# All TensorE products as 128 by 128 tiles, and merged blocks turned with queries and keys, in an attention and retention layer on eight cores

## Chip, cores and metric

The kernel runs as one launch on the eight cores of one Trainium2 chip, each core with its own share of the tokens and no exchange between cores. The metric is the device time in microseconds of the slowest core, as a median over runs. The engines are named as in the profile: PE is TensorE, DVE is VectorE, ACT is ScalarE, POOL is GpSimd, SP issues transfers; PEld is PE's weight load.

## The reference, cut to what matters

```python
h = rmsnorm(x)
qa, ka, va, qr, kr, vr, g_ret, gate_a, gate_r = split(h @ w_in)
qa, ka = rmsnorm(qa), rmsnorm(ka)             # 8 heads, two maps of 64 per head
qr, kr = rotary(qr), rotary(kr) / 8           # retention: 64 wide per head
# prompt: causal by chunks of 64; sample: 32 streams of 32 frames over 2048 cached keys
p = softmax(qa @ ka.T / 8);  a = p[map 0] - lam * p[map 1]
o_a = rmsnorm(a @ va) * (1 - lam_init)
o_r = (qr @ kr.T * decay) @ vr + (qr @ state) * q_decay;  state = c * state + (kr * k_decay).T @ vr
mix = sigmoid(gate_a) * o_a + sigmoid(gate_r) * rmsnorm(o_r) * silu(g_ret)
x = x + mix @ w_o;  x = x + swiglu(rmsnorm(x));  x = x + sigmoid(rmsnorm(x) @ w_pg) * (p @ w_ple)
```

## The kernel before

A core owns 17 blocks of 128 tokens (16 of the prompt, one, number SAMP = 16, of four sample streams of 32 frames) and sees 16 prompt blocks of another core for keys and values. There are three stages. The first norms all 33 blocks and stores them transposed in HBM. The second, attention and retention, goes through 8 heads of 17 steps, 136 steps in all. The third does the output product, the SwiGLU and the gate.

In the second stage PE's order is written by a planner, `tensor_order`. It lays two lists of work over each other by counted columns: the attention tiles (`S`, scores, and `V`, weights by values, two tiles behind) and the steps' other work from `fill_items`. A step u has projections `O` (other core's block), `X` and `Y` (own block), each of four parts; `T`, which turns the queries, keys and rotated rows of step u - 1; `R`, the retention products of step u - 2; and up to three places `TM`, which turn finished output blocks ("merged blocks", `mixb`) into `mixT`. `follow_order` then places the work of ACT, DVE and POOL behind each PE item by a lag, and each of these engines executes its list strictly in that order. A merged block comes up for turning TURN_LAG (8 us of counted columns) after its last `V`.

`T`, `R`, `TM` and `MS` (state update of the sample streams, once a head) all write PSUM bank 4, the shared bank. A filling may start only when DVE has emptied the one before: `hold_shared` (line 622) waits for that. So each `TM` is a filling of its own: PE waits for DVE, turns (line 732), and DVE copies to `mixT` (line 1017) before the next `T` or `R` may begin.

Most products have a full 128 by 128 stationary tile. These have a smaller one:

- `T`: two turns of 64 columns of `rot` (line 632), after three of `knb` (line 629).
- `R`: `rot` by `vrp`, 64 columns (lines 642, 643, 645); `trT` by `trT`, 64 rows (646); `AT` by `vrp`, full (652); `trT` by `Sbf`, 64 rows (653). For the sample block eight products of 32 columns (657, 659), four of them with 64 rows.
- The causal mask of a diagonal score tile: one row, `mrow` (678), 128 of them in all.
- Sample attention: each of the four streams has its own 32 output rows. The cached part has 16 products of 32 columns for each half of a stream's cache (720; 64 halves); the streams' own keys have one score product (692) and two of 32 by 32 (724) per stream and head, 32 of each.

The blocks of normed tokens (`hT`) come from HBM two steps ahead through two slots; SP issues each fetch when `Y` of two steps before is done, and after the key output (`kf`) of that step.

Of the kernel before, what the change touches and what calls it, by code (L numbers as in the profile page):

```python
# [14 lines left out]
NH = 8  # L15
# [28 lines left out]
def fill_items(u):  # L44
# [24 lines left out]
    items.append((("TM",), 0))  # L69
# [51 lines left out]
def tensor_order():  # L121
# [3 lines left out]
    order, merged, now = [], [], 0  # L125

    def turn_merged():
        nonlocal now
        due = tuple(block for at, block in merged if at <= now)[:TURN_MAX]
        if due:  # L130
            now += 128 * len(due)
            order.append((now, ("TM", due)))
            del merged[:len(due)]
# [32 lines left out]
    return order  # L166
# [15 lines left out]
TURN_MAX = 4  # L182
SCORE_BANKS, SUM_BANKS = (0, 1, 2), (3, 5)
TENSOR = tensor_order()
# [48 lines left out]
TURNED = {block: item for item in TENSOR if item[0] == "TM" for block in item[1]}  # L233
# [62 lines left out]
def build_program():  # L296
# [9 lines left out]
    for name, shape in [  # L306
# [6 lines left out]
            ("c_tri", [128, 2, 128]), ("c_chn", [64, 4, NH]), ("c_ov", [128, 1]), ("c_mrow", [1, 256])]:  # L313
# [132 lines left out]
def attention_phase(st, nc, sem, sb, psum, ident, epsT, mixT, W, wo_in, w_o, ckT, cvp, sr, w_in, g_q, g_k, g_sub, g_rn, lam_q, lam_k, c_cos,  # L446
                    c_sin, c_dec, c_cat, c_epsr, c_tri, c_chn, c_ov, c_mrow, k_own, v_own, ret_p, ret_s, hT_scr, **_):
# [6 lines left out]
    tri = sb(st, "tri", [128, 2, 128])  # L454
    chn = sb(st, "chn", [64, 4, NH])
    ov = sb(st, "ov", [128, 1])
    mrow = sb(st, "mrow", [1, 256], BF16)
    G = sb(st, "G", [128, 6, 64])
# [14 lines left out]
    s0b = sb(st, "s0b", [64, 4, 128], BF16)  # L473
# [10 lines left out]
    rot = sb(st, "rot", [128, 4, 3, 64], BF16)  # L484
# [6 lines left out]
    Sbf = sb(st, "Sbf", [64, 2, 128], BF16)  # L491
# [9 lines left out]
    PT = sb(st, "PT", [128, 4, 512], BF16)  # L501
# [17 lines left out]
    mrow_in = sem("B_mrow_in")  # L519
# [21 lines left out]
    pM, pAT, pOR, pMF, pMS = bank(4, 0, 128)[0:64, :], bank(4, 128, 256), bank(4, 256, 384), bank(4, 384, 512)[0:64, :], bank(4)[0:64, :]  # L541
# [16 lines left out]
    with nc.Block() as block:  # L558
        def sync_engine(e):
# [11 lines left out]
            for dst, src in [(cosT[:, :, :, :], c_cos), (sinT[:, :, :, :, :], c_sin), (dec[:, :, :], c_dec), (cat[:, :, :], c_cat),  # L571
                             (epsr[:, :, :], c_epsr), (tri[:, :, :], c_tri), (chn[:, :, :], c_chn), (ov[:, :], c_ov),
# [3 lines left out]
            for j in range(6):  # L576
                e.dma_start(out=G[:, j, :], in_=bc_rows((g_q if j < 2 else g_k).tensor, 0, 64)).then_inc(consts_in, 16)
# [27 lines left out]
        def tensor_engine(e):  # L605
# [17 lines left out]

            def turn(h, t):
# [6 lines left out]
                for j in range(2):  # L631
                    mm = e.transpose(out=pT[0:64, (3 + j) * 128:(4 + j) * 128], in_=rot[:, u % 4, j, :], identity=ident[:, :])
                mm.then_inc(x_filled, 1)

            def retention(h, t):
                u = 17 * h + t
                hold_shared(("R", h, t))
                if u < NSTEP:
                    q.wait_ge(vr_done, u + 1)
                    if t < SAMP:  # L640
                        if t:
                            e.matmul(pM, lhsT=rot[:, (u - 1) % 4, 1, :], rhs=vrp[:, (u - 1) % 4, 0, :], start=True, stop=False)
                        e.matmul(pM, lhsT=rot[:, u % 4, 2, :], rhs=vrp[:, u % 4, 1, :], start=(t == 0), stop=True)
                    else:
                        e.matmul(pMF, lhsT=rot[:, (u - 1) % 4, 1, :], rhs=vrp[:, (u - 1) % 4, 0, :], start=True, stop=True)
                    mm = e.matmul(pAT, lhsT=trT[:, u % 3, 1, :], rhs=trT[:, u % 3, 0, :], start=True, stop=True)
                if u:
# [6 lines left out]
                    else:  # L654
                        for s in range(4):
                            own = slice(32 * s, 32 * s + 32)
                            e.matmul(pOR[own, :], lhsT=AT[:, v % 2, own], rhs=vrp[:, v % 4, 0, :], start=True, stop=False,
                                     tile_position=(0, 32 * s))
                            mm = e.matmul(pOR[own, :], lhsT=trT[:, v % 3, 0, own], rhs=s0b[:, s, :], start=False, stop=True,
                                          tile_position=(0, 32 * s))  # L660
                mm.then_inc(x_filled, 1)

            def stream_states(h):
                u = 17 * h + SAMP
                hold_shared(("MS", h))
                e.matmul(pMS, lhsT=rot[:, u % 4, 1, :], rhs=vrs[:, :, :].rearrange("p s c -> p (s c)"), start=True, stop=True).then_inc(
                    x_filled, 1)

            def scores(kind, h, i, g):
# [5 lines left out]
                if kind == "P":  # L675
                    queries = QT[:, slot(u, Q_RING), :, :].rearrange("p m q -> p (m q)")
                    if g == i:
                        e.matmul(bank(b, 0, 256).rearrange("p (m q) -> p m q", m=2)[:, :, 0:64], lhsT=mrow[0:1, 0:128],
                                 rhs=mrow[0:1, 128:256].rearrange("p (m q) -> p m q", m=2), start=True, stop=False, skip_group_check=True)
# [3 lines left out]
                else:  # L683
# [7 lines left out]
                    else:  # L691
                        mm = e.matmul(psum[s:s + 32, b * 512:b * 512 + 64], lhsT=KT[:, h % 2, 32, s:s + 32], rhs=queries, start=True,
                                      stop=True, tile_position=(0, s))
                mm.then_inc(s_filled, 1)

            def weigh(kind, h, i, g):
# [14 lines left out]
                else:  # L711
                    s = 32 * (i // 2)
                    rows = slice(s, s + 32)
                    q.wait_ge(vc_in[i % 2], 16 * (4 * h + i // 2 + 1))
                    for k in range(8 if g == 0 else 1):
                        for m in range(2):
                            c = k * 64 + m * 32
                            out = psum[rows, ob * 512 + m * 129:ob * 512 + (m + 1) * 129]
                            if g == 0:
                                mm = e.matmul(out, lhsT=PT[:, n % 4, c:c + 32], rhs=Vc[:, i % 2, k, 0:129],  # L720
# [1037 lines left out]
```

## Time and profile before

| | |
|---|---|
| median of 3 runs (lowest, highest) | 2440.45 us (2437.93, 2441.18) |
| the profiled execution | 2450.12 us, span of its slowest core (core 3) 2448.6 us |
| busy on that core | PE 2214.1 us (90%), DVE 59%, ACT 57%, POOL 38% |
| spans of the eight cores | 2427.7 to 2448.6 us |

The page's busy time of PE counts a product from its start to its modelled end, and products overlap in the array, so a stretch that reads as full may still have room between the starts of two products. Starts in the order of time tell that; waits are listed by what ended them.

### The profile page before, as it was taken

What the parts mean: (1) busy time and instruction counts of PE and PEld (TensorE: products, weight loads), DVE (VectorE), ACT (ScalarE), POOL (GpSimd) and SP (SyncE); (2) the same over time, 40 slices, a digit from 0 to 9 for tenths busy, and PEclk for the clock granted to TensorE, in tenths of its full rate; (3) what the DMA queues carried; (4) which work ended last, traced back from release to release, by engine and by line L of the source; (5) the groups of instructions that cost most, each with busy time, mean ns of one, the idle gap of its engine ahead of it and who ended that gap; (6) DMA issues with size and microseconds to landing.
All of it is one profiled execution on the core that took longest, in us unless ns stands there. A gap on an engine that the chain in (4) does not pass through costs nothing. (4 is left out here: it accounts for less than half of the span.)

```text
span 2448.6 us, 60210 instructions; the slowest of 8 cores (2427.7 to 2448.6 us)
## 1 busy us (share of the span) xinstructions
PE 2214.1 (90%) x16706; PEld 1311.3 (54%) x16706; DVE 1454.0 (59%) x3998; ACT 1393.7 (57%) x3386; POOL 924.3 (38%) x1784
## 2 busy tenths in 40 slices
PE   2258999899999999999999999999879999999998
PEld 2113665566565566566666655655534555555444
DVE  4326766676765776776676676676244544444464
ACT  6524876677776777777777777777543111111164
POOL 1225455455554545555555554544200000000036
PEclk9998999999999999999999999999899999999999
DMA  8553336535535634543643542642592222232013
GB/s 264 196 126 85 83 85 106 82 67 115 95 72 91 103 78 101 96 84 88 115 81 82 107 85 68 112 90 54 66 194 60 43 40 38 31 48 30 1 45 118
DMA packets 203876, 215.77 MB, mean 88 GB/s; under 512 B 79200, under 2 KB 139872, under 8 KB 203424
## 3 DMA queue, kind: packets, MB, share of 16 engines
q0 software_dynamic: 113744, 82.13, 25.2%
q1 hardware_dynamic: 89808, 129.80, 17.7%
q8 instruction: 145, 2.38, 0.4%
q14 instruction: 179, 1.47, 0.2%
HBM read 248.65 MB, written 36.70 MB: 117 GB/s over the span
## 5 line engine op out<-in xcount | busy, mean ns | idle before, releaser
L616 PE MATMUL psum<-W,hT 128*128 128x512 bf16 (+1 forms) x3200 | 925.6, 380 | 70.7 <-DMA W<-w_in 36.1
L784 ACT ACTIVATE PT<-psum 128x512 bf16<-128x512 f32 (+1 forms) x1184 | 677.9, 586 | 201.2 <-PE psum L681 171.1
L708 PE MATMUL psum<-V,PT 128*128 128x129 bf16 x4352 | 430.6, 221 | 3.0 <-ACT PT L784 2.6
L681 PE MATMUL psum<-QTz,KT 128*128 128x256 bf16 x2176 | 422.3, 276 | 0.0
L708 PEld LDWEIGHTS psum<-V,PT 128*128 128x128 bf16 x4352 | 326.1, 99 | 175.8 <-issue 16.0
L616 PEld LDWEIGHTS psum<-W,hT 128*128 128x128 bf16 x3200 | 275.5, 99 | 147.4 <-issue 96.6
L1537 ACT ACTIVATE sgC<-psum 128x436 bf16<-128x436 f32 (+1 forms) x110 | 58.7, 534 | 397.0 <-PE psum L1448 397.0
L681 PEld LDWEIGHTS psum<-QTz,KT 128*128 128x128 bf16 x2176 | 182.2, 98 | 147.3 <-issue 5.4
L1598 DVE TENSOR_TENSOR x<-psum,x 128x1024 f32<-128x1024 f32 x136 | 166.4, 1224 | 89.7 <-PE psum L1462 88.4
L1071 POOL TENSOR_TENSOR rt<-z,sinT 128x192 f32<-128x192 f32 (+1 forms) x136 | 92.6, 681 | 256.8 <-ACT Eg L771 252.5
L1462 PE MATMUL psum<-Wd,actT 128*128 128x512 bf16 x748 | 181.6, 381 | 4.3 <-DVE x L1598 4.3
L1448 PE MATMUL psum<-mixT,Wu 128*128 128x436 bf16 (+1 forms) x880 | 180.8, 349 | 3.4 <-DVE actT L1591 3.4
L1448 PE MATMUL psum<-mixT,Wg 128*128 128x436 bf16 (+1 forms) x880 | 180.4, 348 | 0.0
L1591 DVE TENSOR_TENSOR actT<-psum,sgC 128x436 bf16<-128x436 f32 (+1 forms) x110 | 67.0, 609 | 166.3 <-PE psum L1448 165.8
L1378 POOL DMA_DIRECT2D Wg<-w_g x11 | 9.9, 901 | 331.8 <-PE psum L1448 316.2
L1091 POOL CAST V<-z 128x128 bf16<-128x128 f32 x128 | 40.2, 314 | 244.4 <-ACT Eg L775 244.3
L1448 PEld LDWEIGHTS psum<-mixT,Wg 128*128 128x128 bf16 x880 | 86.2, 98 | 82.5 <-issue 1.1
L1448 PEld LDWEIGHTS psum<-mixT,Wu 128*128 128x128 bf16 x880 | 86.3, 98 | 79.8 <-issue 4.7
L1462 PEld LDWEIGHTS psum<-Wd,actT 128*128 128x128 bf16 x748 | 72.4, 98 | 87.0 <-issue 9.7
L879 DVE TENSOR_TENSOR kn<-z,rs 128x384 f32<-128x384 f32 (+1 forms) x136 | 79.2, 582 | 53.3 <-ACT rs L794 52.0
L768 ACT ACTIVATE z<-psum 128x448 f32<-128x448 f32 x128 | 69.6, 544 | 63.7 <-PE psum L616 54.1
L870 DVE TENSOR_TENSOR kn<-z 128x384 f32<-128x384 f32 (+1 forms) x136 | 86.5, 636 | 30.8 <-ACT Eg L771 29.4
(156 smaller groups left out, 3724.9 us busy)
## 6 DMA issues: line engine op xcount, KB each, us to landing
hT<-hT_scr SPq DMA_DIRECT2D x128, 512.0 KB, 4.1
W<-w_in POOLq DMA_DIRECT2D x32, 512.0 KB, 6.4
KcT<-ckT POOLq DMA_DIRECT2D x64, 256.0 KB, 5.8
Vc<-cvp POOLq DMA_DIRECT2D x64, 256.0 KB, 7.6
xt<-x_own SPq DMA_DIRECT2D x17, 512.0 KB, 5.5
k_own<-kf SPq DMA_DIRECT2D x136, 64.0 KB, 1.6
v_own<-zy SPq DMA_DIRECT2D x136, 64.0 KB, 1.8
xtc<-x_own SPq DMA_DIRECT2D x17, 512.0 KB, 6.8
```

The lines of the kernel that those rows point to most:

```text
L616: mm = e.matmul(bank(b, 0, w), lhsT=hT[:, u % HT_SLOTS, 1 if kind == "O" else 0, kt, :], rhs=W[:, h % 2, kt, c0:c0 + w], start=(kt == 0), ...
L681: mm = e.matmul(bank(b, k * 256, (k + 1) * 256), lhsT=KT[:, h % 2, 2 * g + k, :], rhs=queries, start=(k == 1 or g < i), stop=True, skip_gr ...
L708: mm = e.matmul(bank(ob, m * 129, (m + 1) * 129), lhsT=PT[:, n % 4, k * 256 + m * 128:k * 256 + (m + 1) * 128], rhs=V[:, h % 2, 2 * g + k, ...
L768: e.activation(out=z[:, u % 2, ZO:ZO + 448], in_=bank(b, 0, 448), func=AF.Copy).then_inc(proj_drained, 1)
L784: e.activation(out=PT[rows, n % 4, 0:w], in_=psum[rows, b * 512:b * 512 + w], func=AF.Exp, scale=0.125).then_inc(exp_done, 1)
L870: e.tensor_tensor(out=kn[:, 0:n, :], in0=src, in1=src, op=ALU.mult).then_inc(sq_done, 1)
L879: e.tensor_tensor(out=kn[:, 0:n, :].rearrange("p j (c d) -> p j c d", c=2), in0=bass.AP(z, (u % 2) * 960 + ZQ, [[1920, 128], [192, n], [64 ...
L1071: e.tensor_tensor(out=rt2[:, u % 2, 0:n, :].rearrange("p j (a b) -> p j a b", a=2), in0=bass.AP(z, (u % 2) * 960 + ZQ + 160, [[1920, 128], ...
L1448: mm = e.matmul(banks(ring, k, 0, c1 - c0), lhsT=w[:, slab % 2, kt, (f % 2) * 128:(f % 2 + 1) * 128], rhs=hT2[:, kt, c0:c1], start=(kt == ...
L1462: mm = e.matmul(banks("P", k, n * 512, (n + 1) * 512), lhsT=actT[:, g % 2, fl, b * 128:(b + 1) * 128], rhs=Wd[:, g % 2, fl, n * 512:(n + 1 ...
L1591: e.tensor_tensor(out=actT[:, g % 2, fl, c0:c1], in0=banks("U", k, 0, c1 - c0), in1=sg[:, n % 2, 0:c1 - c0], op=ALU.mult).then_inc(drained ...
L1598: e.tensor_tensor(out=x1[:, b, :], in0=banks("P", k), in1=x1[:, b, :], op=ALU.add).then_inc(drained["P"][k % 2], 1)
```

## The change

Operands with 64 or fewer rows or columns are widened to 128, with zeros or with neighbouring data whose result nobody reads. `rot` is one row of 256 columns per step, and 128 columns from each third are taken (`rotated`); `trT`, `Sbf` and `s0b` get 128 partitions, the lower half zero; `mrow` gets 128 rows, all but the first zero. In the sample attention the weights `PT` are read 128 columns wide at the stream's place, so that the stream's 32 output rows are right and the other 96 are not read; for its own keys ACT's exponential gets a bias (`smask`) that makes the other streams' rows zero, and the 32 by 32 products become full ones. The sample block's four products with `AT` become one; its four with `s0b` stay 32 columns wide. POOL zeroes five buffers more at the stage's start, and PE now waits for that. `tri` is loaded as bf16 by POOL, `G` has three rows in place of six.

Merged blocks that are due are turned at the end of `T`, in the same filling of the shared bank, at most three, and DVE copies them behind its copies of that `T`; `TM` fillings remain only after the last step. `T` moves from between parts `X` 1 and 2 to behind all of `X`.

```diff
     part("O", 2, 3)
-    part("X", 0, 1)
-    if t == SAMP:
-        part("X", 2, 3)
+    part("X", 0, 1, 2, 3)
     if 1 <= u <= NSTEP:
         items.append((("T",) + divmod(u - 1, NOWN), 640))
-    if t < SAMP:
-        part("X", 2, 3)
-    part("Y", 0)
-    items.append((("TM",), 0))
-    part("Y", 1, 2)
-    items.append((("TM",), 0))
-    part("Y", 3)
-    items.append((("TM",), 0))
+    part("Y", 0, 1, 2, 3)
+    if u > NSTEP:
+        items.append((("TM",), 0))
...
+        if item[0] == "T":
+            turns[item[1:]] = due_blocks()
...
-TURN_MAX = 4
+TURN_MAX = 3
...
-    trT = sb(st, "trT", [64, 3, 2, 128], BF16)
+    trT = sb(st, "trT", [128, 3, 2, 128], BF16)
...
-    PT = sb(st, "PT", [128, 4, 512], BF16)
+    PT = sb(st, "PT", [128, 4, 608], BF16)
...
+    def rotated(u, j):
+        return rot[:, u % 4, 64 * j:64 * j + 128]
...
+            def turn_blocks(blocks, c0):
+                mm = None
+                for k, block_ in enumerate(blocks):
+                    q.wait_ge(mixb_done, MERGE[block_] + 1)
+                    mm = e.transpose(out=pT[:, c0 + k * 128:c0 + (k + 1) * 128], in_=mixb[:, MERGE[block_] % MERGE_RING, :],
+                                     identity=ident[:, :])
+                return mm
...
                 for j in range(2):
-                    mm = e.transpose(out=pT[0:64, (3 + j) * 128:(4 + j) * 128], in_=rot[:, u % 4, j, :], identity=ident[:, :])
+                    mm = e.transpose(out=pT[:, (3 + j) * 128:(4 + j) * 128], in_=rotated(u, j), identity=ident[:, :])
+                mm = turn_blocks(TURNS[h, t], 640) or mm
                 mm.then_inc(x_filled, 1)
...
-                            e.matmul(pM, lhsT=rot[:, (u - 1) % 4, 1, :], rhs=vrp[:, (u - 1) % 4, 0, :], start=True, stop=False)
-                        e.matmul(pM, lhsT=rot[:, u % 4, 2, :], rhs=vrp[:, u % 4, 1, :], start=(t == 0), stop=True)
+                            e.matmul(pM, lhsT=rotated(u - 1, 1), rhs=vrp[:, (u - 1) % 4, 0, :], start=True, stop=False)
+                        e.matmul(pM, lhsT=rotated(u, 2), rhs=vrp[:, u % 4, 1, :], start=(t == 0), stop=True)
...
-                        e.matmul(bank(b, 0, 256).rearrange("p (m q) -> p m q", m=2)[:, :, 0:64], lhsT=mrow[0:1, 0:128],
-                                 rhs=mrow[0:1, 128:256].rearrange("p (m q) -> p m q", m=2), start=True, stop=False, skip_group_check=True)
+                        e.matmul(bank(b, 0, 256).rearrange("p (m q) -> p m q", m=2)[:, :, 0:64], lhsT=mrow[:, 0:128],
+                                 rhs=mrow[:, 128:256].rearrange("p (m q) -> p m q", m=2), start=True, stop=False, skip_group_check=True)
...
+                            mm = e.matmul(bank(ob, m * 129, (m + 1) * 129), lhsT=PT[:, n % 4, k * 64 + m * 32:k * 64 + m * 32 + 128],
+                                          rhs=Vc[:, i % 2, k, 0:129] if g == 0 else V[:, h % 2, 32, 0:129],
+                                          start=(g == 0 and k == 0 and m == 0), stop=(g == i % 2 and k == 7 * (1 - g) and m == 1),
+                                          skip_group_check=True)
...
-                e.tensor_copy(out=trT[:, u % 3, :, :], in_=pT[0:64, 384:640].rearrange("p (j c) -> p j c", j=2)).then_inc(x_drained, 1)
+                mm = e.tensor_copy(out=trT[0:64, u % 3, :, :], in_=pT[0:64, 384:640].rearrange("p (j c) -> p j c", j=2))
+                mm = evict_blocks(TURNS[h, t], 640) or mm
+                mm.then_inc(x_drained, 1)
...
             q.wait_ge(mrow_in, 16)
+            q.wait_ge(pads_set, 1)
```

Two places of the second stage show what moves. The first is PE around the `T` of one step in the middle of the stage (`knb` and `rot`: queries, keys and rotated rows; `mixb`: merged blocks; `W`: projections; `KT` and `V`: attention; `mrow`: mask). Before:

```order
L629 MATMUL psum<-ident,knb 128x128 x3
L632 MATMUL psum<-ident,rot 64x128 x2
L681 MATMUL psum<-QTz,KT 128x256 x2
L616 MATMUL psum<-W,hT 128x512 x2
L708 MATMUL psum<-V,PT 128x129 x4
L616 MATMUL psum<-W,hT 128x512 x2
L678 MATMUL psum<-mrow 128x2x64
L681 MATMUL psum<-QTz,KT 128x256 x2
L708 MATMUL psum<-V,PT 128x129 x4
L616 MATMUL psum<-W,hT 128x512 x2
L681 MATMUL psum<-QTz,KT 128x256 x2
L732 MATMUL psum<-ident,mixb 128x128 x2
```

The same `T` on PE after the change:

```order
L721 MATMUL psum<-V,PT 128x129 x4
L692 MATMUL psum<-mrow 128x2x64
L695 MATMUL psum<-QTz,KT 128x256 x2
L643 MATMUL psum<-ident,knb 128x128 x3
L646 MATMUL psum<-ident,rot 128x128 x2
L634 MATMUL psum<-ident,mixb 128x128 x3
L721 MATMUL psum<-V,PT 128x129 x4
L622 MATMUL psum<-W,hT 128x512 x2
L695 MATMUL psum<-QTz,KT 128x256 x2
L622 MATMUL psum<-W,hT 128x512 x2
L721 MATMUL psum<-V,PT 128x129 x4
L695 MATMUL psum<-QTz,KT 128x256 x2
```

The turns of `mixb` now stand directly behind those of `rot`, which are 128 wide, and the next filling of the bank is `R`, behind the whole of `Y` and half of the next `O`.

The second place is DVE in the step after: the copies out of the bank behind a `T` (`KT`, `QTz`, `trT`) and those of merged blocks (`mixT`), with what each waits for. Before:

```order
L911 COPY KT<-psum 128x256 [waits B_x_filled]
L915 COPY QTz<-psum 64x128 x2
L916 COPY trT<-psum 64x256
L976 COPY oa<-psum 128x258 [waits B_pv]
L981 RECIPROCAL l2r<-oa 128x1 [waits B_oa_drained]
L983 SCALAR_TENSOR_TENSOR el<-oa 128x1 [waits B_lnu]
L986 SCALAR_TENSOR_TENSOR lr<-l2r,neglam,oa 128x1 [waits B_l2r]
L990 SCALAR_TENSOR_TENSOR uu<-oa,lr 128x128 [waits B_lr]
L994 SCALAR_TENSOR_TENSOR junkB,ssu<-uu 128x128 [waits B_u,B_ssu]
L870 TENSOR_TENSOR kn<-z 128x384 [waits B_proj_drained,B_kf]
L873 TENSOR_REDUCE ss<-kn 128x6 [waits B_sq,B_lns]
L1017 COPY mixT<-psum 128x128 [waits B_x_filled]
```

The same on DVE after the change:

```order
L924 COPY KT<-psum 128x256 [waits B_x_filled]
L928 COPY QTz<-psum 64x128 x2
L929 COPY trT<-psum 64x256
L936 COPY mixT<-psum 128x128 x2
L881 TENSOR_TENSOR kn<-z 128x384 [waits B_proj_drained,B_kf]
```

The copies to `mixT` have no wait of their own any more, and nothing stands between them and the copies of `T`.

## Rows read from the trace of the kernel before

**Rows 1.** Page, first line: the execution and its slowest core.

```profile
span 2448.6 us, 60210 instructions; the slowest of 8 cores (2427.7 to 2448.6 us)
```

**Rows 2.** Windows, second stage: length, busy PE, PEld, DVE, ACT, POOL, clock, DMA.

```profile
142.00:1770.00 1628.00, 1533.33 (x13018) 963.21 (x13019) 1085.99 (x3616) 1155.79 (x2946) 813.73 (x1673) 0.97 0.46 88
```

**Rows 3.** Timeline, PE, a mask product and a `T` (start, length, products).

```profile
805.55 0.39 PE L708 MATMUL psum<-V,PT 128*128 128x129 bf16 x4
805.88 0.23 PE L678 MATMUL psum<-mrow 1*128 1x128 bf16 x1
806.03 0.39 PE L681 MATMUL psum<-QTz,KT 128*128 128x256 bf16 x2
806.26 0.59 PE L616 MATMUL psum<-W,hT 128*128 128x512 bf16 x2
806.69 0.39 PE L708 MATMUL psum<-V,PT 128*128 128x129 bf16 x4
806.92 0.33 PE L629 MATMUL psum<-ident,knb 128*128 128x128 bf16 x3
807.18 0.30 PE L632 MATMUL psum<-ident,rot 128*64 128x128 bf16 x2
807.41 0.41 PE L689 MATMUL psum<-QTz,KcT 128*128 128x64 bf16 x8
```

**Rows 4.** Timeline, PE, the `R` of the same step.

```profile
802.65 0.39 PE L708 MATMUL psum<-V,PT 128*128 128x129 bf16 x4
802.98 0.24 PE L642 MATMUL psum<-vrp,rot 128*64 128x128 bf16 x1
803.05 0.22 PE L643 MATMUL psum<-vrp,rot 128*64 128x128 bf16 x1
803.21 0.23 PE L646 MATMUL psum<-trT 64*128 64x128 bf16 x1
803.37 0.23 PE L652 MATMUL psum<-vrp,AT 128*128 128x128 bf16 x1
803.53 0.23 PE L653 MATMUL psum<-Sbf,trT 64*128 64x128 bf16 x1
803.69 0.39 PE L681 MATMUL psum<-QTz,KT 128*128 128x256 bf16 x2
```

**Rows 5.** Timeline, PE, 16 products of 32 columns on half a cache.

```profile
810.23 1.09 PE L720 MATMUL psum<-Vc,PT 128*32 128x129 bf16 x16
811.25 1.04 PE L616 MATMUL psum<-W,hT 128*128 128x512 bf16 x4
```

**Rows 6.** Waits of PE over the whole span: total us, times, longest.

```profile
PE psum L616 <- DMA hT<-hT_scr: 28.2, 21, 3.8
...
PE psum L629 <- DVE knb L885: 9.5, 7, 1.7
PE psum L732 <- DVE mixT L1017: 9.3, 5, 3.7
PE psum L732 <- DVE trT L916: 8.0, 6, 2.4
PE psum L642 <- DVE mixT L1017: 7.3, 7, 2.3
...
PE psum L708 <- ACT PT L784: 2.6, 8, 0.7
```

**Rows 7.** Windows, 4 us behind the longest wait for the bank.

```profile
827.00:831.00 4.00, 3.56 (x18) 1.99 (x19) 2.60 (x8) 2.09 (x6) 1.50 (x4) 0.61 1.01 143
```

**Rows 8.** Timeline, ACT, last tiles of the stage.

```profile
1752.63 5.69 ACT L784 ACTIVATE PT<-psum 128x512 bf16<-128x512 f32 x11 [0.76 <-PE psum L681]
```

**Rows 9.** Timeline, POOL, the zeroing at the second stage's start.

```profile
116.92 2.73 POOL L1146 MEMSET QTz<- 128x3072 bf16 x1
```

**Rows 10.** Timeline, PE, first products of the second stage.

```profile
142.28 5.93 PE L616 MATMUL psum<-W,hT 128*128 128x448 bf16 x16 [36.07 <-DMA W<-w_in]
```

**Rows 11.** Windows, core 0, early in the second stage.

```profile
150.00:300.00 150.00, 131.90 (x748) 68.02 (x762) 94.03 (x297) 80.95 (x214) 69.23 (x146) 0.78 0.32 77
```

**Rows 12.** Windows, core 3, a stretch of the third stage.

```profile
1900.00:2000.00 100.00, 100.00 (x523) 51.09 (x522) 49.74 (x54) 12.81 (x24) 5.03 (x6) 1.00 0.27 39
```

More of the change, by code:

```diff
@@ L121, in tensor_order, with due_blocks, turn_merged @@
 def tensor_order():
-    order, merged, now = [], [], 0
-    def turn_merged():
+    order, merged, turns, now = [], [], {}, 0
+    def due_blocks():
         nonlocal now
         due = tuple(block for at, block in merged if at <= now)[:TURN_MAX]
+        now += 128 * len(due)
+        del merged[:len(due)]
+        return due
+    def turn_merged():
+        due = due_blocks()
         if due:
-            now += 128 * len(due)
             order.append((now, ("TM", due)))
-            del merged[:len(due)]
     def put(item, cols):
@@ L165, in tensor_order @@
         turn_merged()
-    return order
+    return order, turns
 FOLLOW = {"O": (("Oe", 0.1),),
@@ L575, in sync_engine @@
                 e.dma_start(out=dst, in_=src).then_inc(consts_in, 16)
-            for j in range(6):
-                e.dma_start(out=G[:, j, :], in_=bc_rows((g_q if j < 2 else g_k).tensor, 0, 64)).then_inc(consts_in, 16)
+            for j in range(3):
+                e.dma_start(out=G[:, j, :], in_=bc_rows((g_k if j else g_q).tensor, 0, 64)).then_inc(consts_in, 16)
             for u in range(NSTEP):
@@ L654, in retention @@
                     else:
+                        e.matmul(pOR, lhsT=AT[:, v % 2, :], rhs=vrp[:, v % 4, 0, :], start=True, stop=False, skip_group_check=True)
                         for s in range(4):
                             own = slice(32 * s, 32 * s + 32)
[L657 to L660, printed above, removed]
+                            mm = e.matmul(pOR[own, :], lhsT=trT[:, v % 3, 0, own], rhs=s0b[:, s, :], start=False, stop=(s == 3),
+                                          skip_group_check=True, tile_position=(0, 32 * s))
                 mm.then_inc(x_filled, 1)
@@ L915, in evict_turn, with evict_blocks @@
                     e.tensor_copy(out=QT[64 * m:64 * m + 64, slot(u, Q_RING), m, :], in_=pT[64 * m:64 * m + 64, 0:128])
-                e.tensor_copy(out=trT[:, u % 3, :, :], in_=pT[0:64, 384:640].rearrange("p (j c) -> p j c", j=2)).then_inc(x_drained, 1)
+                mm = e.tensor_copy(out=trT[0:64, u % 3, :, :], in_=pT[0:64, 384:640].rearrange("p (j c) -> p j c", j=2))
+                mm = evict_blocks(TURNS[h, t], 640) or mm
+                mm.then_inc(x_drained, 1)
+            def evict_blocks(blocks, c0):
+                mm = None
+                for k, (h, i) in enumerate(blocks):
+                    mm = e.tensor_copy(out=mixT[:, h, i * 128:(i + 1) * 128], in_=pT[:, c0 + k * 128:c0 + (k + 1) * 128])
+                return mm
             def advance_state(h, t):
@@ L1015, in evict_mix @@
                 q.wait_ge(x_filled, SHARED["TM", blocks])
-                for k, (h, i) in enumerate(blocks):
-                    mm = e.tensor_copy(out=mixT[:, h, i * 128:(i + 1) * 128], in_=pT[:, k * 128:(k + 1) * 128])
-                mm.then_inc(x_drained, 1)
+                evict_blocks(blocks, 0).then_inc(x_drained, 1)
             for item in ORDER:
@@ L1145, in gpsimd_engine @@
             e.memset(Vc[:, :, :, 128:130], 1.0)
+            e.memset(rot[:, :, :], 0.0).then_inc(rot_set, 1)
+            e.memset(trT[:, :, :, :], 0.0)
+            e.memset(Sbf[:, :, :], 0.0)
+            e.memset(s0b[:, :, :], 0.0)
+            e.memset(PT[:, :, :], 0.0)
             e.memset(QT[:, :, :, :], 0.0).then_inc(pads_set, 1)
             q.wait_ge(gains_done, 1)
+            q.wait_ge(pads_set, 1)
             for item in ORDER:
```

92 lines of the change are left out of this document (45 added, 47 removed).

## The prediction

> **What bounds the kernel now.** I read the page first: the execution's slowest core has a span of 2448.6 us [rows 1]. The change touches the second stage alone, so the next view is the windows of that stage: it lasts 1628 us, PE is busy for 1533 of them, ACT for 1156, DVE for 1086, POOL for 814 [rows 2]. PE bounds it, and the others have 470 us or more of room. A full PE is not yet a PE at its peak, so I read the starts of products in the order of time. Four products of 129 columns on full tiles take 0.23 us from the first start to the next one's (806.69 to 806.92), about 0.0575 us each, and two of 256 columns take 0.23 us (806.03 to 806.26) [rows 3]. That is the pace of a stream without holes. The reader should now look for places where the shape of the stationary tile, the figure before the second star, changes.
>
> At the mask product, which has one row, four products and it take 0.48 us (805.55 to 806.03) where five of full tiles take 0.29: 0.19 us lost, half going in and half coming out [rows 3]. In `R` the start of each product that follows one of another shape is 0.16 us behind it, though 128 columns pass in 0.0575; only the second of two alike (802.98 to 803.05) comes quickly [rows 4]. None of it is listed as a wait, and the products between are too short to hide a wait. The list of waits adds the second loss: PE waits 9.3 + 8.0 + 7.3 = 24.6 us until DVE has emptied the shared bank before or behind a turn of merged blocks [rows 6].
>
> **The change, part by part.** The sum is made against the profiled execution, 2450.1 us; the median of the runs shown is 2440.45, 9.7 below it. Counts are from the code: 136 steps, 128 diagonal tiles, 8 heads.
>
> - Holes at changes of shape. `R` (802.65 to 803.69) takes 1.04 us for nine products that need 9 x 0.0575 = 0.52, so 0.52 go to its five changes and one narrow load [rows 4]; 128 times, 66.6 us. The sample block has nine changes a head, at 0.10 each 7.2 us. `T` (806.92 to 807.41) takes 0.49 us for five products that need 0.29: 0.20 lost [rows 3], 136 times, 27.2 us. The mask: 128 x 0.19 = 24.3 us. The cached part: 16 products take 1.02 us (810.23 to 811.25) where 0.92 would do, so 0.10 at the way out [rows 5], and I take as much for the way in; the own keys' products I price alike. 64 + 32 + 32 groups x 0.20 = 25.6 us. Together 150.9. Left are the `s0b` products, 16 changes, 1.6 us; 24 products fewer in the sample blocks give 1.4. **Minus 151**, between 135 (0.09 a change) and 160.
> - Width itself: a product's pace goes by moving columns, which stay. The 16 narrow products of the cached part come at 0.0575 each and the exit hole [rows 5], as full ones do, so widening them costs nothing. This is where a rule of the Trainium skill speaks against the change: "TensorEngine Tiling (Array Packing)", Performance Considerations, has small products on separate tiles run side by side, up to fourfold. By it the 1024 cached products would now take 1024 x 0.0575 / 4 = 15 us and afterwards 59, and the sum would be some 44 us smaller. The row shows them one behind the other, so I take nothing.
> - The shared bank. After the change 136 merged blocks need 8 fillings instead of 119, and `T` and `R` stand half a step apart in the order, where before a turn stood one or two projection parts behind `T`. DVE has then some 4 us or more to copy, against copies of 0.2 to 0.3 us each, so the 24.6 us [rows 6] go except for a few at the stage's end: **minus 22**, between 8 and 35 (with the smaller waits for that bank that are not shown).
> - The clock behind long waits. Behind the longest of them the granted clock of 4 us is 0.61, a mixture of its two levels, 1.2 and 2.4 GHz [rows 7]: about 1.6 us lost. A handful of these go: **minus 6**, between 0 and 16.
> - `T` behind all of `X`. Early in the stage, where no attention fills the gaps, PE waits for `knb` at `T`, 7 times, 9.5 us [rows 6]. Four products of 0.22 us now come first: **minus 5**, between 0 and 8.
> - What is late next. A step, now 1628 / 136 = 12.0 us, gets some 1.2 us shorter, and chains that PE did not see come closer. `hT` already ends 21 waits, 28.2 us [rows 6]; its fetch waits for `Y` and the key output of two steps before. In these 21 steps part of the gain is lost, 0.4 of 1.2 us each: **plus 8**, between 0 and 25. The exponential ends 8 waits of 2.6 us [rows 6]; ACT's share goes from 71% to 79%. I take **plus 6**, between 0 and 30. In the last 70 us ACT is the bound, eleven tiles in 5.69 us, 0.52 each [rows 8], against 0.46 of PE [rows 3]; some 50 changes lie there and give nothing: **plus 5**.
> - New waits at `T`: the turns of merged blocks wait for `mixb`, with the attention products, projections and next `R` queued behind them on PE. Blocks come due by the same lag as before, and `T` is then the next chance, so they are older when turned; a few us at most, inside the terms above.
> - The start. POOL zeroes 4992 columns more; 3072 took 2.73 us [rows 9], so some 4.4 us, ending before 125 us. PE's first product starts at 142.28 us, held by `W` [rows 10], which covers it; `W` is issued ahead of the zeroing. Without that cover PE would wait those 4.4 us. Two small transfers ahead of `W`, and three fewer of SP's ahead of DVE's first work, cancel: 0, between -2 and +2.
> - DVE and ACT do the same work in other shapes; 32 exponentials of 32 rows become 128 rows. Both have room [rows 2]: 0.
>
> Sum: -151 - 22 - 6 - 5 + 8 + 6 + 5 = **-165 us**. The profiled execution would go to 2285, the median to **2275 us**, ratio 0.932.
>
> **The rivals.**
>
> *Covered gain.* The stage is nearly bound by chains as well: a fetch of `hT` cannot leave before `Y` and the key output of two steps before, and these chains don't shorten with PE. If half the steps came to wait for it, 68 x 1.2 = 82 us would come back: 2357 us. For it speaks that 21 steps wait already; against it, that the other 115 show no wait at all, in a stage where DVE loses its stops in front of the bank. Chance 0.10.
>
> *Slower: the clock.* Early in the stage core 0 was granted 0.78 for 150 us [rows 11], against 0.97 on core 3 over the whole stage [rows 2]. If denser products brought the whole stage down to that, its 1628 - 165 = 1463 us would grow by 0.97 / 0.78 - 1 = 0.24, some 356 us, and the time would be 2631 us. The gain is gone once this lasts for 46% of the stage (165 of 356). Against it: in the third stage PE is busy for 100.00 of 100 us at a clock of 1.00 [rows 12], as dense as the second can become. The Trainium skill, "TensorE: Matmul & The Clock Gate", Part 1, has such a limit, 13/16 of the clock on a die whose cores multiply densely. By that rule the price stands as given; the third stage does not agree with it as a rule for every dense stretch. Chance 0.03.
>
> *The shape is not the cause.* The holes could come from what these products wait for, or from the change of operand. Then only the bank, the clock and `knb` give something, about 30 us: 2410 us. Against it: `AT` to `Sbf` (803.37 to 803.53) loses 0.10 us though both wait at the same place, ahead of the first of them, and the mask product waits for nothing [rows 3, 4]; the three turns of `knb` behind attention products lose nothing although they wait for DVE [rows 3]. Chance 0.04.
>
> **How the numbers follow.** The forecast has 0.83. With its terms at their bounds it reaches from 2226 to 2357; not all go one way, and 2245 to 2325 holds most of it. The range is 2240 to 2335: it leaves out the three rivals and the ends of the terms, together 2 in 10. What a measurement can tell from no change is about 0.2%, 5 us. Faster takes the forecast, the covered gain and the third rival, less a remainder for these and small faults: 0.96; the same 0.01; slower is the clock, 0.03.
>
> **What would show it.** In the profile after, `R` should run from its first start to the next product in about 0.29 us for five products instead of 0.71, `T` likewise without the 0.20, the mask without 0.19; that decides the third rival. PE's waits for `mixT` and `trT` should fall from 24.6 us to a few; DVE should have one group of copies behind each `T`. The second stage should end some 165 us earlier and the third keep its length. If `hT` or the exponential ends much more than 28 and 3 us of waits, the gain was covered; if the clock of the second stage is below 0.95, the clock took it. The forecast is wrong if the holes stay, or if waits of PE grow by more than 50 us.

## The result, and the profile after

The changed kernel takes **2341.9 us** against 2440.81 before, medians of four executions each: 99 us faster. Each kernel had one much longer execution (2586.23 us, with one die granted 0.82 to 0.83, and 2531.66 us before); without these two the medians are 2340.39 and 2440.45, and the ratio is 0.959 (95% interval 0.957 to 0.962). The forecast was 165 us and a range that ended at 2335. The profiled execution took 2338.75 us. Its page, first lines, answers to [rows 1]:

```profile
span 2337.2 us, 59966 instructions; the slowest of 8 cores (2318.6 to 2337.2 us)
PE 2062.5 (88%) x16682; PEld 1288.1 (55%) x16682; DVE 1456.5 (62%) x3998; ACT 1373.6 (59%) x3386; POOL 912.3 (39%) x1790
```

PE's busy time fell from 2214.1 to 2062.5 us, 151.6, while the span fell by 111.4. So PE did lose about what the forecast said, and stands idle for 40 us more. First, the places where the holes were: timeline of PE after the change (start, length, products), answering to [rows 3 to 5].

```profile
1002.64 0.33 PE L643 MATMUL psum<-ident,knb 128*128 128x128 bf16 x3
1002.81 0.28 PE L646 MATMUL psum<-ident,rot 128*128 128x128 bf16 x2
1002.92 0.28 PE L634 MATMUL psum<-ident,mixb 128*128 128x128 bf16 x2
1003.03 0.38 PE L695 MATMUL psum<-QTz,KT 128*128 128x256 bf16 x2
...
1004.34 0.22 PE L692 MATMUL psum<-mrow 128*128 128x128 bf16 x1
1004.40 0.38 PE L695 MATMUL psum<-QTz,KT 128*128 128x256 bf16 x2
...
1007.50 1.08 PE L728 MATMUL psum<-Vc,PT 128*128 128x129 bf16 x16
1008.42 0.22 PE L657 MATMUL psum<-vrp,rot 128*128 128x128 bf16 x1
1008.47 0.22 PE L658 MATMUL psum<-vrp,rot 128*128 128x128 bf16 x1
1008.53 0.22 PE L661 MATMUL psum<-trT 128*128 128x128 bf16 x1
1008.58 0.22 PE L667 MATMUL psum<-vrp,AT 128*128 128x128 bf16 x1
1008.64 0.22 PE L668 MATMUL psum<-Sbf,trT 128*128 128x128 bf16 x1
1008.70 1.35 PE L622 MATMUL psum<-W,hT 128*128 128x448 bf16 x6
```

The reader compares starts. `R`'s five products take 0.28 us to the next one's start (1008.42 to 1008.70) where they took 0.71 [rows 4]. `T`, now with two merged blocks, takes 0.39 us for seven products (1002.64 to 1003.03), 0.056 each; the mask product 0.06 (1004.34 to 1004.40); the 16 cached products, now full, 0.92 (1007.50 to 1008.42). Every hole of [rows 3 to 5] is gone.

Next, what took the 40 us: PE's waits after the change (total us, times, longest), answering to [rows 6].

```profile
PE psum L622 <- DMA hT<-hT_scr: 56.7, 37, 3.8
PE psum L721 <- ACT PT L790: 43.6, 63, 2.0
...
PE psum L634 <- DVE mixb L1033: 4.9, 4, 3.6
...
PE psum L643 <- DVE knb L896: 2.0, 3, 1.0
...
PE psum L634 <- DVE mixT L936: 1.2, 1, 1.2
```

The waits for the shared bank fell from 24.6 us to 2.1 (the row of `mixT`, and two of 0.5 and 0.4), those for `knb` at `T` from 9.5 to 2.0. But `hT` ends 56.7 us of waits where it ended 28.2, and the exponential 43.6 where it ended 2.6. A balance of the two profiled executions: -151 (holes) -22.5 (bank) -7.5 (`knb`) +28.5 (`hT`) +41.0 (exponentials) is -111.5, and the spans differ by 111.4; that it closes so well is partly chance, since small waits and the clock are not in it: the profiled execution before was 10 us above the median, with a mean granted clock of 0.977 on the core shown, against 0.985 after.

Nearly all of it lies in the second stage. Its first product starts at 140.76 us (142.28 in [rows 10]) and its last exponential ends at 1655.05; before, that was at 1761.80. Timelines of ACT, the last row of the stage, before and after:

```profile
1759.98 1.82 ACT L784 ACTIVATE PT<-psum 128x512 bf16<-128x512 f32 x4 [0.15 <-PE psum L681]
```

```profile
1654.74 0.31 ACT L795 ACTIVATE PT<-psum,smask 128x64 bf16<-128x64 f32 x1
```

So the stage went from 1619.5 to 1514.3 us, 105 less. Why are `hT` and the exponentials late? Three more views of the changed kernel say what these two wait for themselves. Waits of ACT:

```profile
ACT PT L790 <- PE psum L695: 68.5, 149, 1.7
ACT lns L803 <- DVE ss L884: 67.0, 68, 4.3
```

The second of these rows before the change:

```profile
ACT lns L792 <- DVE ss L873: 18.5, 19, 2.6
```

Waits of DVE:

```profile
DVE KT L924 <- PE psum L634: 51.7, 41, 3.6
```

Waits of SP's queue:

```profile
SPq L292 <- POOL kf L1099: 1208.8, 136, 22.1
```

ACT executes its list in order. In 68 places it stands at `lns`, the first step of the key scales, until DVE has the sums of squares (`ss`); before, it stood there 19 times. Exponentials that PE's `V` products wait for are queued behind `lns`. DVE's copies of `T` stood ahead of the norms in its list before, too, but with other work between and with a `T` that PE did two parts of `X` earlier. Now the norms come directly behind these copies, which wait for a `T` behind all of `X` (`KT`, 41 times, 51.7 us, where its row read 24.4 before). SP, also in order, stops at the key output (`kf`) in every one of the 136 steps, as it did before (1312.2 us), and the next fetch of `hT` is queued behind it; `kf` in turn needs the key scales. From landing to the first product that uses a block, the median over the steps behind the first two, taken from the landing times and PE's starts, was 2.3 us before and is 0.9 after.

### The profile page after: what moved, and what is told of

It is laid out like the page before. It is cut to its first block and busy times, and to the rows that moved or that the text cites. A ratio compares the mean times of both kernels' runs of the same rounds, so it can differ in the third digit from the quotient of the medians.

```text
span 2337.2 us, 59966 instructions; the slowest of 8 cores (2318.6 to 2337.2 us)
## 1 busy us (share of the span) xinstructions
PE 2062.5 (88%) x16682; PEld 1288.1 (55%) x16682; DVE 1456.5 (62%) x3998; ACT 1373.6 (59%) x3386; POOL 912.3 (39%) x1790
## 5 line engine op out<-in xcount | busy, mean ns | idle before, releaser
L622 PE MATMUL psum<-W,hT 128*128 128x512 bf16 (+1 forms) x3200 | 915.7, 377 | 101.1 <-DMA hT<-hT_scr 56.7
L790 ACT ACTIVATE PT<-psum 128x512 bf16<-128x512 f32 x1088 | 620.5, 601 | 72.5 <-PE psum L695 68.5
L721 PE MATMUL psum<-V,PT 128*128 128x129 bf16 x4352 | 427.3, 220 | 50.2 <-ACT PT L790 43.6
L721 PEld LDWEIGHTS psum<-V,PT 128*128 128x128 bf16 x4352 | 320.4, 98 | 239.3 <-issue 102.5
L695 PE MATMUL psum<-QTz,KT 128*128 128x256 bf16 x2176 | 417.6, 274 | 0.0
L695 PEld LDWEIGHTS psum<-QTz,KT 128*128 128x128 bf16 x2176 | 191.6, 98 | 135.5 <-issue 2.8
L426 PE MATMUL psum<-ident,hb 128*128 128x128 bf16 x264 | 33.4, 306 | 72.8 <-DVE hb L409 72.8
L896 DVE TENSOR_TENSOR knb<-kn,G 128x384 bf16<-128x384 f32 (+1 forms) x136 | 85.3, 627 | 14.9 <-DVE kn L890 0.9
```

What stands on the lines that cost most here:

```text
L622: mm = e.matmul(bank(b, 0, w), lhsT=hT[:, u % HT_SLOTS, 1 if kind == "O" else 0, kt, :], rhs=W[:, h % 2, kt, c0:c0 + w], start=(kt == 0), ...
L695: mm = e.matmul(bank(b, k * 256, (k + 1) * 256), lhsT=KT[:, h % 2, 2 * g + k, :], rhs=queries, start=(k == 1 or g < i), stop=True, skip_gr ...
L721: mm = e.matmul(bank(ob, m * 129, (m + 1) * 129), lhsT=PT[:, n % 4, k * 256 + m * 128:k * 256 + (m + 1) * 128], rhs=V[:, h % 2, 2 * g + k, ...
L790: e.activation(out=PT[:, n % 4, 0:w], in_=bank(b, 0, w), func=AF.Exp, scale=0.125).then_inc(exp_done, 1)
L896: e.tensor_tensor(out=knb[:, u % 2, 0:n, :].rearrange("p j (c d) -> p j c d", c=2), in0=kn[:, 0:n, :].rearrange("p j (c d) -> p j c d", c= ...
```

## The experiments

Two theories stood against each other at first. Theory A: the missing gain sits in two chains, the fetch of `hT` behind the key output, and the place of `T` and of the copies behind it (which makes the key scales and, behind them, the exponentials late). Rival B: ACT's own pace makes the exponentials late, whatever shortens PE. Later expectations narrow these down. Times are medians, ratios against the kernel before on the same chip (2441.25, 2443.34 and 2442.84 us in the three groups of runs).

**One part alone: full tiles, with `T`, `TM` and `X` in the order of before.**

```diff
-    part("X", 0, 1, 2, 3)
+    part("X", 0, 1)
...
+    part("Y", 0)
+    items.append((("TM",), 0))
...
-            turns[item[1:]] = due_blocks()
+            turns[item[1:]] = ()
```

> Full 128 by 128 tiles alone: turns of merged blocks as fillings of their own, and T between X 1 and X 2, both as before the change. Theory A (the holes are gone, but two chains that end in PE came closer: the hT fetch behind the key output, and DVE's norms behind its copies of T, which hold ACT's list and with it the exponentials): the holes give 145 us back here too, the shared bank's 25 us of waits stay, and with T in its old place the waits of PE for exponentials are under 20 us; time 2325 to 2345, about that of the whole change. Rival B (ACT's own pace: whatever shortens PE meets the exponentials): exponentials end 35 us of waits or more here too, hT 50, time 2355 to 2375.

Measured: 2367.7 us, ratio 0.967 (0.962 to 0.973). PE's waits in this run:

```profile
PE psum L629 <- DMA hT<-hT_scr: 49.7, 34, 3.5
...
PE psum L641 <- DVE trT L936: 18.4, 17, 3.0
PE psum L650 <- DVE orb L972: 17.4, 19, 2.7
PE psum L664 <- DVE mixT L943: 12.0, 9, 2.5
PE psum L728 <- ACT PT L797: 11.3, 23, 1.3
```

The time lies in rival B's range and outside theory A's; of the rows, the exponentials (11.3, with ACT's wait at `lns` at 20.0 us) fit A, `hT` fits B, and the bank fits neither. Widening alone brings `hT` up to 49.7 us, and with a faster PE the waits for the bank grow (18.4 + 12.0 and 10.1 more for `mixT`), as do those for `orb`, DVE's copy of the result of `R` out of the same bank (17.4, from 6.7). So a faster PE falls short with `T` in its old place as well: by the forecast's own terms widening alone should have given 151 - 8 - 6 - 5 = 132 us, and it gave 74. That speaks against ACT's own pace without settling it, as PE's stops at the bank also give ACT time.

**The other part alone: the tiles of before, blocks turned in `T`, `T` behind `X`.**

```diff
-    trT = sb(st, "trT", [128, 3, 2, 128], BF16)
+    trT = sb(st, "trT", [64, 3, 2, 128], BF16)
...
-    PT = sb(st, "PT", [128, 4, 608], BF16)
+    PT = sb(st, "PT", [128, 4, 512], BF16)
...
-                    mm = e.transpose(out=pT[:, (3 + j) * 128:(4 + j) * 128], in_=rotated(u, j), identity=ident[:, :])
+                    mm = e.transpose(out=pT[0:64, (3 + j) * 128:(4 + j) * 128], in_=rot[:, u % 4, j, :], identity=ident[:, :])
```

> Merged blocks turned with T, and T behind all of X, with the tile shapes of before. Theory A: waits for the shared bank fall from 25 us to a few, but norms start later on DVE and the exponentials end some 10 to 20 us of waits though PE is no faster; hT waits about 30; time 2425 to 2440, nearly nothing gained. Rival B: the 25 us are gained in full and no new waits come, since PE is as slow as before; time 2405 to 2418.

Measured: 2417.7 us, ratio 0.989 (0.983 to 0.995). The bank's waits are gone, `hT` stays at 30.3, and this is ACT's row at the key scales:

```profile
ACT lns L797 <- DVE ss L878: 55.7, 52, 4.2
```

The order alone, without any faster PE, takes it from 18.5 to 55.7 us, and PE's waits for exponentials from 2.6 to 21.4. These rows are theory A's; the time, though, is rival B's (2405 to 2418). The two parts alone give 74 and 24 us, together about the whole of 99.

**`T` back between the parts of `X`, all else as changed.**

```diff
-    part("X", 0, 1, 2, 3)
+    part("X", 0, 1)
...
+    if t < SAMP:
+        part("X", 2, 3)
     part("Y", 0, 1, 2, 3)
```

> The changed kernel with T back between X 1 and X 2, merged blocks still in it. Theory A: DVE has copied T before the norms come up, ACT's wait for the sums of squares falls from 67 us to 30 or less, the exponentials end under 20 us of PE's waits where they ended 44; time 2310 to 2325. Rival B: the waits for exponentials stay within 10 us of 44, time 2335 to 2345.

Measured: 2342.3 us, ratio 0.960 (0.951 to 0.970), no difference from the changed kernel that its interval could tell, where theory A had 2310 to 2325. ACT's wait at `lns` falls to 24.9 us and the exponentials to 22.2, nearly as theory A has it (30 or less, under 20); but PE's waits now read:

```profile
PE psum L626 <- DMA hT<-hT_scr: 55.7, 33, 3.6
...
PE psum L647 <- DVE orb L969: 25.9, 27, 3.0
PE psum L725 <- ACT PT L794: 22.2, 36, 3.1
...
PE psum L647 <- DVE knb L900: 10.4, 8, 1.8
```

What the exponentials gave back, `T` takes by waiting for `knb` and for the bank (`orb`). The place of `T` is a cause of the late scales, but moving it back only moves the wait.

**The fetch ahead of the key output.** It needs only the slot that `Y` of two steps before frees, so it may go out ahead of that step's key output in SP's list, and not behind it.

```diff
-                if 1 <= u < NSTEP - HT_SLOTS + 1:
-                    fetch_hT(u + HT_SLOTS - 1)
+                if u < NSTEP - HT_SLOTS:
+                    fetch_hT(u + HT_SLOTS)
```

> The changed kernel with SP's fetch of hT issued as soon as Y of two steps before is done, ahead of the key and value outputs of that step instead of behind them. Theory A: blocks land some 4 us earlier, hT ends under 10 us of waits in place of 57, time 2295 to 2320, less where the exponentials take the place. Rival (landing is set by the DMA engines and not by the issue): waits for hT stay over 40 us, time 2330 to 2345.

Measured: 2292.6 us, ratio 0.938 (0.933 to 0.943), 49 us faster than the change alone. SP's waits:

```profile
SPq L292 <- PE psum L622: 651.2, 133, 12.1
...
SPq L292 <- POOL kf L1099: 525.1, 129, 11.3
```

PE's waits:

```profile
PE psum L721 <- ACT PT L790: 57.0, 74, 3.7
```

SP now waits in two parts, for `Y` (PE) and then for `kf`, and the fetch leaves between them. From landing to use the median is now 5.9 us, and `hT` ends 2.9 us of PE's waits: the order of issue set the landing, and not the DMA engines as the rival had it. Part of the freed time was taken by the exponentials, 57.0 after 43.6.

**The same edit in the kernel before.** Is `hT`'s order something that the change brought?

> The kernel before with the early fetch alone. Theory A: the 28 us of waits for hT go to under 5 and nothing takes their place at PE's old pace; time 2408 to 2418. Rival (the shared bank or the exponentials take the place): 2428 to 2441.

Measured: 2403.5 us, ratio 0.984 (0.982 to 0.987): 40 us, more than expected (2408 to 2418) and more than the 28.2 us of waits that it takes away. So the order of SP cost 40 us before and 49 after. The difference, 9 us, lies within the uncertainty of the two (their intervals reach 6 and 11 us to either side), so the change added little or nothing to that cost that can be told, though the row of `hT` grew by 28.5: a wait's row tells where PE stands, not what it would gain without it. With the early fetch in both kernels the change is worth 2403.5 - 2292.6 = 111 us, with the same uncertainty.

**Norms ahead of the copies of `T` on DVE,** with the early fetch.

```diff
-          "X": (("Xe", 0.1), ("SW", 1.2), ("D1", 1.8), ("D3", 3.0), ("N", 3.6), ("D2", 4.6), ("KO", 5.2)),
+          "X": (("Xe", 0.1), ("SW", 1.2), ("D1", 0.3), ("D3", 3.0), ("N", 3.6), ("D2", 4.6), ("KO", 5.2)),
...
+                q.wait_ge(knb_done, u)
```

> The changed kernel with the early fetch, and DVE's sums of squares for the key scales (norms) placed ahead of its copies of T instead of behind them. Theory A, as left by the runs so far (once hT is early, the exponentials are late because ACT stands at the key scales until DVE's sums come): ACT's wait for the sums falls from 67 us to under 30, PE's for the exponentials from 57 to under 30, time 2265 to 2280. Rival B (ACT's own pace): PE's waits for exponentials stay within 10 us of 57, time 2288 to 2298.

Measured: 2372.0 us, ratio 0.972 (0.970 to 0.973), 79 us slower than with the early fetch alone, which neither expectation had. DVE's waits:

```profile
DVE kn L882 <- ACT Eg L775: 177.4, 105, 3.5
```

Now DVE stands at the norms until ACT has emptied `X`, 105 times, and holds the copies of `T` and everything else behind them. ACT's wait at `lns` falls to 30.5, that for merged blocks rises to 132.1. In a list that is executed in order, an item put ahead of its input holds up all that stands behind it.

**Key scales later in the lists,** with the early fetch: 0.8 us more lag for `N` (scales, ACT), `D2` and `KO` (what uses them).

```diff
-          "X": (("Xe", 0.1), ("SW", 1.2), ("D1", 1.8), ("D3", 3.0), ("N", 3.6), ("D2", 4.6), ("KO", 5.2)),
+          "X": (("Xe", 0.1), ("SW", 1.2), ("D1", 1.8), ("D3", 3.0), ("N", 4.4), ("D2", 5.4), ("KO", 6.0)),
```

> The changed kernel with the early fetch, and the key scales later in ACT's list by 0.8 us of counted columns, with the steps that use them (normalising on DVE, key output) later by as much; DVE's copies of T stay ahead of the norms. Theory A: ACT passes exponentials ahead of the scales, its wait for the sums falls under 30 us, PE's for exponentials under 35, time 2268 to 2284. Rival B: no change, 2288 to 2298.

Measured: **2267.0 us**, ratio 0.928 (0.927 to 0.930), 26 us faster than with the early fetch alone. ACT's row at the key scales:

```profile
ACT lns L803 <- DVE ss L884: 11.1, 21, 1.4
```

PE's row for the exponentials:

```profile
PE psum L721 <- ACT PT L790: 38.2, 51, 1.9
```

The wait at `lns` goes from 67.2 to 11.1 us and that for the exponentials from 57.0 to 38.2 (under 35 were expected). That `lns` held exponentials up is shown by this; that it is all that does so is not, as 38.2 us are left.

**Late key scales without the early fetch** (the last diff alone).

> The changed kernel with the late key scales but its own fetch, behind the key output, which now comes 0.8 us of columns later too. Theory A: hT ends more of PE's waits than the 57 us of the changed kernel, 80 us or more, and takes back what the exponentials give; time 2340 to 2365, no faster than the changed kernel. Rival (the two chains add up independently): exponentials down by 20 us, hT as before, 2312 to 2325.

Measured: 2363.5 us, ratio 0.967 (0.965 to 0.969), 22 us slower than the change. The row of PE:

```profile
PE psum L622 <- DMA hT<-hT_scr: 88.5, 43, 8.9
```

The exponentials fall to 27.0 us, but the later key output takes the fetch with it. The two chains hang together: with the fetch behind `kf`, the later scales that help the exponentials hurt `hT`.

**Merged blocks later too** (`EN`, `MX`, on top of both edits): does the rest of the exponentials' waits come from ACT standing at `lnu`, the blocks' norm?

```diff
-          "V": (("E", 0.5), ("EN", 3.0), ("MX", 4.5)),
+          "V": (("E", 0.5), ("EN", 3.8), ("MX", 5.3)),
```

> The early fetch and the late key scales, and the scales of merged blocks (and their merging on DVE) later as well, by 0.8 us of counted columns. Theory A (exponentials are late where ACT stands at a scale until DVE's sums come): ACT's wait for the blocks' sums falls from 64 us to under 35, PE's for exponentials from 38 to under 25, time 2250 to 2262. Rival B (ACT's own pace from here on): 2263 to 2272.

Measured: 2267.5 us, ratio 0.927 (0.924 to 0.930), no gain. The wait at `lnu`, 63.8 us in the run before, leaves the head of the list, and the exponentials still end 31.1 us of PE's waits. So `lnu` costs nothing that counts, and the time is that of the rival, ACT's own pace from here on. That this is the cause is not shown by it.

**What each part is worth where nothing covers it.** Three runs take back one part each. First, one-row mask products, with the early fetch:

> The changed kernel with the early fetch, and the 128 mask products with one row again instead of 128. Two changes of shape come back at each, 128 times 0.19 us, 24 us. If PE's stream bounds the stage: 2311 to 2319. If a wait stands behind most of them and covers them: 2294 to 2304.

Measured: 2303.0 us, ratio 0.943 (0.942 to 0.945): 10.4 us slower, of the 24 that the mask's holes cost PE. PE's waits for exponentials fall from 57.0 to 51.6 us, so some of the holes are covered by waits that would have come in their place; how much, the intervals of the two runs leave open. Second, the tiles of before in the best kernel (early fetch, late scales, `T` as changed):

> The tile shapes of before, with everything else as in the best run so far: merged blocks turned with T, T behind X, early fetch, late key scales. Against that run, 2267 us, it tells what the widening is worth when the two chains are out of the way. If PE's stream bounds: the holes cost their 147 us, 2400 to 2415. If waits still cover half as the mask run showed: 2335 to 2365.

Measured: 2377.4 us, ratio 0.972 (0.970 to 0.975): 110 us slower, between the two expectations. Third, merged blocks in fillings of their own again, all else as in the best kernel:

```diff
+    part("Y", 0)
+    items.append((("TM",), 0))
...
-            turns[item[1:]] = due_blocks()
+            turns[item[1:]] = ()
```

> Full tiles, T behind X, early fetch, late key scales, but merged blocks in fillings of their own as before the change: tells what turning them with T is worth. Theory A: waits for the shared bank of 30 to 60 us come back and nothing covers them, 2290 to 2310. Rival (turning them with T gains nothing once DVE copies them behind T anyway): 2263 to 2275.

Measured: 2343.3 us, ratio 0.959 (0.957 to 0.961): 76 us slower, much more than expected (2290 to 2310). PE's row of the bank:

```profile
PE psum L637 <- DVE trT L932: 70.9, 78, 4.4
```

With `T` behind all of `X`, the first place for a `TM` is one projection part behind it, where it was three parts behind before the change, and PE waits there 78 times until DVE has emptied `T`. So the 76 us are the price of own fillings with `T` in its new place; in the kernel before they ended 24.6 us of waits.

## Why the prediction missed, point by point

- **Holes, -151: right.** The starts show each of the places at its price, and PE's busy time fell by 151.6 us. Part of that is the lower clock of the profiled execution before: between the tiles of before in the changed order and the changed kernel, with clocks alike (0.987 and 0.985), it falls by 134.0 (2196.5 to 2062.5). Summed from the starts over the second stage, where the full clock was granted and PE did not wait, 1422 changes of shape lose 136 us before and 16 lose 1.6 after, just under 0.10 each. The third rival (another cause than the shape) is dead: `R`, `T` and the mask stand behind the same producers as before, and are quick. By the Trainium skill, "TensorEngine Tiling (Array Packing)", Key Properties, a change of tiling mode drains the engine. The trace agrees, with about 0.10 us for each change [rows 3, 4]. How much of it reaches the end depends on what else is late: 74 us with the order of before, 76 with the changed order, 110 in the best kernel, where the exponentials still grow from 17.6 to 38.2 us of waits as PE gets faster.
- **Width itself, 0: right.** Full tiles stream at the pace of narrow ones (16 products in 0.92 us). The gain that the Trainium skill has for small tiles side by side ("TensorEngine Tiling (Array Packing)", Performance Considerations) was not there to lose.
- **Shared bank, -22: right** (24.6 to 2.1 us), with the order that goes with it. Its reading of the order before was off: the first place for a turn stood three parts behind `T`, and not one or two. What hangs on it was not seen: with `T` in its new place and turns left in their own fillings, 76 us.
- **Clock behind long waits, -6: open.** In the profiled executions the cores' mean clock is 0.984 to 0.992 after and 0.974 to 0.987 before, and in the second stage of the cores shown 0.98 against 0.97 [rows 2]; the sign agrees, the size can't be told apart.
- **`T` behind all of `X`, -5: its price was not seen.** What it names came true (`knb`, -7.5). It followed PE's queue alone. The move brings DVE's copies, which wait for `T`, close in front of the norms, so ACT waits at `lns` for 67.0 us instead of 18.5 with exponentials behind it. The tiles of before with the new order show the same (55.7), and `T` put back undoes it (24.9). It is not by itself what the forecast lacks: with `T` put back the time is the same (2342.3).
- **What is late next, +8 and +6: the step that failed.** The term was mis-sized. The rows grew by 28.5 (`hT`) and 41.0 us (exponentials), beyond the upper bounds of 25 and 30: 69.5 where 14 were allowed, 55.5 more, and the profiled execution missed its 2285 by 54. (The median missed 2275 by 67, as the 10 us by which the profiled execution stood above the median before did not return after.) The runs say more than the rows, though. It is no single chain: widening alone fell short by 58 us with `T` in its old place, where `hT`, the bank and `orb` made PE wait, and `T` put back in the changed kernel brought `orb` and `knb` up in place of the exponentials. In each order a shorter step met a chain that had too little to spare. In the changed order two of them are shown by taking them away: the fetch (49 us, of which 40 were there before the change) and the key scales (26 us). With the early fetch in both kernels the exponentials' waits go from 2.8 to 57.0 us and the change gives 111, not the 173 that the other terms sum to without `hT`; that row is 54 of the 62 us, but as a row it shows where PE stands, and only the 26 us are shown as gain.
- **New waits at `T`** (`mixb`, 4.9 us) and **the start** (first product 1.5 us earlier): right. **The tail, +5**: the last 71 us have 5.0 us of waits for exponentials, where 72 us had 2.5; small, as said.
- **The covered gain** came nearest, 2357 against 2341.9. It was given 0.10 because 115 steps showed no wait. That was the error of reading: no wait is no margin. The blocks landed 2.3 us ahead of their use in the median, in 46 of 134 steps less than 1.2 (those that waited included), and each step was to become 1.2 us shorter; both could be read before. But its mechanism, half the steps at the fetch, is not what happened: 37 steps waited for `hT`, and the exponentials did as much. That its time lies so near is in part luck.
- **The clock rival** is out: no core of the compared executions was below 0.982. The Trainium skill has beside it a limit of 13/16 of the clock once three cores of a die run dense products ("TensorE: Matmul & The Clock Gate", Part 1). The profiled executions don't bear it out for this load: from 1900 to 2300 us of the one before, PE of all eight cores is busy for 398 to 400 us at a granted clock of 1.00.

**Open.** Why exponentials still end 31 to 38 us of PE's waits with late key scales and late blocks. ACT's own pace may be part of it: it waited for scores for 171.1 us before, 68.5 after and 48.0 in the best kernel, so it has less to spare; no run makes ACT faster. Where some 20 us go between the two kernels with early fetch: holes -151, bank 25.5 to 2.0 us, `knb` and `orb` 20.5 to 9.9 us and exponentials +54 make -131, and the medians differ by 111. `T` back inside `X` together with the early fetch was not tried, nor were late key scales in the kernel before.

## What to carry to other kernels

A change of tile shape between short products cost PE a hole of about 0.10 us here that no list of waits shows; starts in the order of time do, and widening to the full tile, with zeros or unread columns, took it away at no cost in pace. Before summing such a gain, read the margin of every chain that feeds the engine (landing to use, in us) against what a step gets shorter, since a chain without waits may have a microsecond to spare, and count the steps with less: the median hides them. And when an item moves in the list of one engine, follow what its output holds up on each of the others that execute in order: here one move on PE went by DVE's copies and ACT's scales to PE's own next products, and two changes of order (fetch before key output, scales 0.8 us later) gave another 75 us, for 2267 us in all.

## What the runs showed that was not expected

A wait can cost more than its row. The early fetch in the kernel before took away 28.2 us of waits and gave 40, and the cores' mean clock went up from 0.980 to 0.988 in the compared executions to 0.985 to 0.989. The other way round, fillings of their own in the best kernel brought 70.9 + 9.1 + 6.2 = 86 us of waits for the bank and took 24 us of those for exponentials away, and cost 76, not 62; its dies were granted less. The best kernel, cores:

```profile
die 0 (median of its cores): 2259.7 us, clock 0.993
die 1 (median of its cores): 2259.8 us, clock 0.992
```

With the turns in fillings of their own:

```profile
die 0 (median of its cores): 2337.3 us, clock 0.983
die 1 (median of its cores): 2336.1 us, clock 0.984
```

That the lower clock is the rest of the price fits (0.01 of some 1400 us of products is 14), but no run holds the clock still, so it is argued and not shown.
